# A streaming encoder trunk on one core: the query projection as Strassen products, turned tiles through DRAM, the residual inside the expert loop

### What does this kernel compute?

```python
x = layer_norm(DN_ALPHA * x + mix, ln1_g, ln1_b)
# memory_attend: 4 heads of 256, mk and mv are (256, 1024) per group
q = (x @ wq).reshape(L, 4, 256)
p = softmax(q k^T * 256 ** -0.5);  o = (p v) @ wo
x = layer_norm(DN_ALPHA * x + o, ln2_g, ln2_b)
# hier_moe: top-1 of 4 groups, top-2 of the 8 experts in it, two gates per token
y[token] = sum of 2: gate * ((silu(x @ w_gate[e]) * (x @ w_up[e])) @ w_down[e])
x = layer_norm(DN_ALPHA * x + y, ln3_g, ln3_b)      # DN_ALPHA = 2 ** 0.25
```

### What does the change do?

- Query projection. Contraction, output columns and tokens are each split in two: weights in blocks a11, a12, a21, a22 (output half first, contraction half second), tokens in b11, b21, b12, b22 (first or second 264 tokens of a group of 528). A unit is two blocks of 128 output columns by one group of 528 tokens; there are eight units. Each takes seven products of four contraction blocks and 264 columns instead of eight. The sums of weights and tokens that go in are made by GpSimd, partly in place (`weight_combos`, `token_combos`), the sums of products that come out by VectorE (`query_sum`) after ScalarE has copied the first product to two places.
- Turned tiles. Tiles 0 to 6 of `x1` and of `x2` are no longer turned on TensorE. SP stores the normed tile, waits for it, and reads it back in four quarters; VectorE turns it by 32x32 blocks (`turn_tile`). Tiles 7 and 8 stay as they were. `x1` is loaded again from DRAM (`x1_again`), because the token sums lie in its place.
- Expert loop. The scaled row block is made by VectorE as gate * product + gathered input row; with gates divided by ALPHA / 2 the sum of a token's two rows then holds the residual. The gathered rows stay until then, in four buffers instead of two. The stores stay on ScalarE's queue, but for two of the four of the last two positions, which are on SP's.
- Tail. Both rows of a token are gathered plainly into two buffers. Tiles 1, 3, 5 and 7 are summed by TensorE (products with the identity), and ScalarE copies them out of PSUM with their sum; the others are summed by VectorE with their sum. The reload of `x2` and VectorE's sum with it are gone.

```diff
+            def query_product(n, i):
+                j, g = QUERY_UNITS[n]
+                a11, a12, s1, a22, s2, s3, s4 = query_weights(j)
+                b11, b21, t1, b22, t2, t3, t4 = query_tokens(g)
+                lhs, rhs = {1: (a11, b11), 2: (a12, b21), 6: (s2, t2), 7: (s3, t3), 4: (a22, t4), 5: (s1, t1),
+                            3: (s4, b22)}[i]
+                ps = free_banks(pe, ("QP", n, i), [products[0] % 6], "act" if i == 1 else "dve")
+                products[0] += 1
+                for k in range(4):
+                    last = mm(ps[:, 0:QT], lhs[:, k, :], rhs[:, k, :], start=(k == 0), stop=(k == 3))
...
+            for n, (j, g) in enumerate(QUERY_UNITS):
+                weights(pe, f"wq{j // 2}")
+                if n == 0:
+                    pe.wait_ge(x1_turned, 5)
+                elif n == 2:
+                    pe.wait_ge(x1_turned, BY_DMA)
+                    emptied(pe, ("X1T", NT - 1))
+                query_product(n, 1)
+                query_product(n, 2)
...
+                pe.wait_ge(x1_combined, 4 * g + 3)
+                pe.wait_ge(wq_combined, 4 * j + 3)
+                query_product(n, 6)
...
             for t in range(NT):
                 if t >= 2:
                     emptied(sp, ("YO", t - 2))
                 sp.dma_start(x_res[0:rows_of(t), t % 2, :], rows_in(t)).then_inc(res_loaded[t % 2], 16)
+                if t >= 2:
+                    u = t - 2
+                    sp.wait_ge(ln_ready, u + 1)
+                    sp.dma_start(x1_dram[u * P:(u + 1) * P, :], x1[:, u, :]).then_inc(x1_stored, 16)
+                    sp.wait_ge(x1_stored, 16 * (u + 1))
+                    if u >= 4:
+                        sp.wait_ge(x1_turned, u - 3)
+                    quarters_of(x1_dram, u, x1_quarters[:, u % 4], x1_back[u % 4])
...
+            sp.dma_start(x1[:, 0:BY_DMA, :], x1_dram.rearrange("(t p) n -> p t n", p=P)).then_inc(x1_again, 16)
...
-            sp.wait_ge(y_done, LAST_POS[NE - 3] + 1)
-            for i in range(2):
-                sp.dma_start(x1[:, 4 * i:4 * i + 4, :],
-                             x2_dram[4 * i * P:4 * (i + 1) * P, :].rearrange("(t p) n -> p t n", p=P)).then_inc(x2_back[i], 16)
...
+            def y_rows(p):
+                _, units, first_unit = POS[p]
+                slot = p % 4
+                dve.wait_ge(y_done, p + 1)
+                wait_count(dve, y_out[slot], 64 * (p // 4))
+                for a in range(units):
+                    u = first_unit + a
+                    last = STT(ye[slot][:, a, :], B_Y[p % 2][:, a * 256:(a + 1) * 256], gates[:, u:u + 1],
+                               xe[slot][:, a, :], ALU.mult, ALU.add)
+                last.then_inc(y_ready, 1)
...
+            for t in PE_SUMS:
+                pe.wait_ge(g_in[t], 32)
+                ps = pair_sum(t)
+                for c in range(2):
+                    for i, g in enumerate((g1, g2)):
+                        last = mm(ps[:, c * 512:(c + 1) * 512], ident, g[:, t, c * 512:(c + 1) * 512],
+                                  start=(i == 0), stop=(i == 1))
...
-            AHEAD = 3
-            for t in range(NT + AHEAD):
-                if t < NT:
-                    pair_row(t, 0)
-                if t >= AHEAD:
-                    pair_row(t - AHEAD, 1)
+            for t in range(NT):
+                for k in range(2):
+                    pair_row(t, k)
```

GpSimd's part for the query projection waits for tile 8's projection, then for the weights:

```diff
+            pool.wait_ge(x1_turned, 5)
+            pool.wait_ge(x1_stored, 16 * 5)
+            token_combos(0)
+            pool.wait_ge(pe_done, jobs[("YO", NT - 1)][0])
+            weights(pool, "wq0")
+            weight_combos(0)
+            emptied(pool, ("YO", NT - 1))
+            weight_combos(1)
```

More of the change, by code:

```diff
@@ L1 @@
+import math
 import numpy as np
@@ L804, in _ @@
                 out_half(t, False)
[L805 to L819 removed]
+            products = [0]
@@ L846, in _ @@
+            emptied(pe, ("QP", len(QUERY_UNITS) - 1, 3))
             emptied(pe, ("MKT", 1, 1))
@@ L1492, in _, with store_y @@
             A(vals[:, 4, :], vals[:, 4, :], ACT.Exp).then_inc(route_exped, 1)
-            B_Y = [psum[:, a * BANK:(a + 2) * BANK] for a in (4, 6)]
             gate_rows = [psum[:, a * BANK:a * BANK + NS * 256].rearrange("p (s m n) -> p s m n", m=2, n=P)[:, :, 0, :]
                          for a in (0, 2)]
-            def store_y(rows, slot, s, units=NS):
-                for q in range(4):
+            def store_y(rows, slot, s, units=NS, quarters=range(4)):
+                for q in quarters:
                     act.dma_start(rows[:, 256 * q:256 * q + 256].rearrange("(a t) n -> t a n", t=32),
@@ L1506, in y_rows @@
                 slot = p % 4
[L1507 to L1512 removed]
                 act.wait_ge(y_ready, p + 1)
[L1514 removed]
+                store_y(y_dram[32 * first_unit:32 * (first_unit + units), :], slot, y_out[slot], units,
+                        range(4) if p < NPOS - 2 else range(2))
             emptied(act, ("GT",))
@@ L1845, in _, with query_sum @@
                 norm_in(t, t, ("YO", t), 0)
-            for m in range(KD):
-                copy_job(("QP", m), thirds(qT[:, m, :]), banked(filled(dve, ("QP", m))))
+                if 1 <= t <= BY_DMA:
+                    u = t - 1
+                    if u == 0:
+                        for i in range(2):
+                            dve.wait_ge(state_out[i], 32 * HH // 2)
+                    dve.wait_ge(x1_back[u % 4], 64 * (u // 4 + 1))
+                    turn_tile(x1T[:, :, cols_of(u)], x1_quarters[:, u % 4]).then_inc(x1_turned, 1)
+            def query_sum(n, i, m, second, other, before_):
+                emptied(dve, ("QP", n, before_))
+                return TT(query_out(n, m, second), other, filled(dve, ("QP", n, i))[:, 0:QT], ALU.add)
+            for n in range(len(QUERY_UNITS)):
+                c11, c12, c21, c22 = (query_out(n, m, second) for m in range(2) for second in range(2))
+                take(query_sum(n, 2, 0, 0, c11, 1), ("QP", n, 2))
+                take(query_sum(n, 6, 0, 1, c12, 1), ("QP", n, 6))
+                take(query_sum(n, 7, 1, 1, c12, 6), ("QP", n, 7))
+                take(query_sum(n, 4, 1, 0, c22, 7), ("QP", n, 4))
+                query_sum(n, 5, 1, 1, c22, 4)
+                take(query_sum(n, 5, 0, 1, c12, 4), ("QP", n, 5))
+                take(query_sum(n, 3, 0, 1, c12, 5), ("QP", n, 3))
             lg = logits[:, :, 0:G]
@@ L2072, in spilled @@
                     V.transpose(hhT[:, b, a], hh[:, a, :].rearrange("p (d k) -> p k d", k=KE)).then_inc(o_h, 1)
+                if isinstance(j, int):
+                    dve.wait_ge(y_out[b], 64 * len(range(b, NPOS, 4)))
+                else:
+                    dve.wait_ge(o_out, 64 * j)
+                dve.wait_ge(o_gate, j + 1)
+                dve.wait_ge(o_dn, 2 * j + 2)
+                for a in range(NS):
+                    last = STT(ye[b][:, a, :], O_Y[:, a * 256:(a + 1) * 256], gate2[:, b, a:a + 1], xe[b][:, a, :],
+                               ALU.mult, ALU.add)
+                last.then_inc(o_y, 1)
             with dve.If(n_over > 0):
```

260 lines of the change are left out of this document (160 added, 100 removed).

### What did one profiled run look like?

How to read it: one execution, slowest core, us unless ns; L and a number is a source line. 1 busy time by engine, 2 the same in 40 slices (tenths; PEclk the granted TensorE clock), 3 DMA queues, 4 the chain that set the end, 5 groups by cost and what they waited for, 6 DMA issues and landing times. The chain is left out here.

```text
span 1779.3 us, 30493 instructions
## 1 busy us (share of the span) xinstructions
PE 1617.4 (91%) x13383; PEld 994.2 (56%) x13383; DVE 713.4 (40%) x1150; ACT 331.7 (19%) x761; POOL 171.9 (10%) x221
## 2 busy tenths in 40 slices
PE   7999999999999899999998999989989888879840
PEld 3564456656654555445665666665657655556520
DVE  3303567437562452333102443463433432333217
ACT  1332346311010442011001111100111010000106
POOL 0000000000110230000100000003111111111014
PEclk9999999999999999999999999978999999989975
DMA  8361030011110323314001001187999999999978
GB/s 220 107 204 49 1 110 36 1 48 48 59 48 5 122 82 123 138 36 145 12 36 48 24 24 59 72 346 302 421 420 422 421 420 421 423 420 423 422 278 243
DMA packets 75309, 321.93 MB, mean 181 GB/s; under 512 B 13721, under 2 KB 30233, under 8 KB 62625
## 3 DMA queue, kind: packets, MB, share of 16 engines
q1 hardware_dynamic: 52192, 277.77, 39.6%
q0 software_dynamic: 6720, 20.72, 3.8%
q10 hardware_dynamic: 16256, 21.37, 3.7%
HBM read 283.72 MB, written 36.11 MB: 180 GB/s over the span
## 5 line engine op out<-in xcount | busy, mean ns | idle before, releaser
L961 PE MATMUL psum<-arena 128*32 128x256 f32 x5376 | 318.8, 399 | 53.6 <-DMA arena<-in_moe_w_up 47.4
L961 PEld LDWEIGHTS psum<-arena 128*32 128x32 f32 x5376 | 204.2, 115 | 165.4 <-issue 82.4
L500 PE MATMUL psum<-arena 128*128 128x512 f32 x528 | 231.1, 596 | 12.3 <-DVE arena L1601 12.3
L1587 DVE COPY arena<-psum 128x512 f32<-128x512 f32 (+8 forms) x123 | 77.8, 633 | 316.4 <-PE psum L500 127.5
L485 PE MATMUL psum<-arena 128*128 128x352 f32 x624 | 185.3, 459 | 0.0
L500 PEld LDWEIGHTS psum<-arena 128*128 128x128 f32 x528 | 99.9, 191 | 131.7 <-issue 131.2
L975 PE MATMUL psum<-arena 128*32 128x256 f32 x2688 | 151.9, 379 | 3.2 <-issue 2.5
L485 PEld LDWEIGHTS psum<-arena 128*128 128x128 f32 x624 | 118.4, 190 | 65.1
L2226 POOL DMA_INDIRECT arena<-x_rows,consts x84 | 79.8, 950 | 703.5 <-DVE arena L2026 352.3
L2016 DVE TENSOR_SCALAR arena<-arena 128x256 f32<-128x256 f32 (+1 forms) x34 | 11.1, 325 | 315.6 <-ACT arena L1522 315.6
L1286 ACT ACTIVATE arena<-psum 128x128 f32<-128x128 f32 (+6 forms) x165 | 75.4, 460 | 298.5 <-PE psum L478 240.2
(11 more groups left out here) (295 smaller groups left out, 1646.8 us busy)
## 6 DMA issues: line engine op xcount, KB each, us to landing
arena<-in_moe_w_gate SPq DMA_DIRECT2D x32, 2048.0 KB, 31.1
arena<-in_moe_w_down SPq DMA_DIRECT2D x32, 2048.0 KB, 38.6
arena<-in_moe_w_up SPq DMA_DIRECT2D x32, 2048.0 KB, 36.1
arena<-in_w_in SPq DMA_DIRECT2D x6, 2048.0 KB, 8.9
y_blocks<-arena ACTq DMA_DIRECT2D x1, 9216.0 KB, 51.5
y_blocks<-arena ACTq DMA_DIRECT2D x64, 96.0 KB, 23.3
y_blocks<-arena ACTq DMA_DIRECT2D x72, 64.0 KB, 25.3
arena<-decay_rows SPq DMA_DIRECT2D x2, 2048.0 KB, 8.0
```

The source lines that it names most:

```text
L500: last = mm(ps[0:n, c * 512:(c + 1) * 512], lhs(k), rhs(k)[:, c * 512:(c + 1) * 512], start=(k == 0), stop=(k == KD - 1))
L961: last = mm(out, xeT[:, b, a, k, :], w[:, :, k, j * P:(j + 1) * P], start=(k == 0), stop=(k == KD - 1))
L1587: take(V.tensor_copy(out, src), key)
```

### What were the times without the change?

| what | us |
|---|---|
| runs | 1777.76, 1781.38, 4289.75 (median 1781.38) |
| the profiled execution | 1781.12 |
| its span, first to last instruction | 1779.3 |
| TensorE, VectorE, ScalarE, POOL busy | 1617.4, 713.4, 331.7, 171.9 |
| mean granted TensorE clock | 0.958 |

### What did the forecast say?

TensorE was taken to bound output projection through cross attention, weight bytes the expert loop, with the DMA also full in the tail. 6.2 + 9.9 + 5.8 + 0 + 1.4 + 4.1 = 27.4 off 1781.12 gave 1754 us, range 1741 to 1768.

### Did it help?

The edit saved 1.7% of the run time.

| | runs, us | median | ratio to before |
|---|---|---|---|
| before | 1776.74 to 4289.75, 4 runs | 1779.57 | |
| after | 1747.74 to 1750.21, 4 runs | 1749.29 | 0.9834 [0.9815, 0.9853] |
| after, on another chip | 1747.57 to 1751.84, 5 runs | 1750.21 | 0.9838 [0.9823, 0.9853] |

The ratio leaves the run of 4289.75 out. The profiled execution of the changed kernel took 1750.21 us, its span 1748.4.

What follows compares the result with a forecast made beforehand.

Steps and rivals of the forecast that it cites:

- Output projection, 6.2: Output projection: seven groups of turning products, 0.88 us each, leave TensorE; the store and read-back cost nothing; 6.2 us less.
- Query projection, 9.9: Query projection: seven products instead of eight, with waits of 5 us for wq0 and 0.6 for GpSimd sums; 9.9 us less.
- the 16% of my row: Query projection: GpSimd sums slow by 16% beside other work, so 0.6 us; the exclusion rule said up to 2.5 more.
- Cross attention, 5.8: Cross attention: seven turned groups leave TensorE, six saving 0.88 us each, the last less for VectorE's turn; 5.8 us less.
- Expert loop, 0: Expert loop: weight bytes bound it, so residual and gate moved to VectorE change nothing; bounds 1 us gained, 4 lost.
- Last store, 1.4: After the loop: the last store's four issues, 2.41 us, take half on two queues; 1.4 us less with the quieter DMA.
- Tail, 4.1: Tail: plain gathers at 317 GB/s, VectorE waiting for tiles 1 and 7; 50 us instead of 54.1, 4.1 less.
- the signs that I had set: Tail: some 50 us from first gather to end would show the forecast right, 45 or 55 wrong.
- the rival of the quicker gather: Tail: gathers quick enough for VectorE's pace with tile 1's wait only; tail 47, time 1751 us; chance 0.12.
- (b): Expert loop: VectorE becomes its bound, late turns starve the weight queue; loop 38 us longer, time 1792; chance 0.09.
- (c): Expert loop: its weights' start is fixed elsewhere, so only the tail's 5.5 us gain remains; time 1776; chance 0.07.
- (a): Query projection and tail: everything hides, no 5 us wait for wq0 and a tail of 45; time 1744; chance 0.20.

Runs made afterwards that it cites:

- experiment 1: Changed kernel with the first query weights (wq0) loaded earlier, ahead of tile 6's round trip and the memory values: 1745.49 us, ratio 0.9818.
- experiment 6: Changed kernel with the cross attention's normed tiles turned on TensorE again: all seven 1754.26 us, ratio 0.9871; tile 6 alone 1751.97 us, 0.9856.
- experiment 5: Changed kernel with one more VectorE reduction, result unused, at every position of the expert loop: 1752.24 us, ratio 0.9859.
- experiment 3: Changed kernel with the reload of eight normed tiles (4.2 MB) after the last weights put back, data unused: 1751.14 us, ratio 0.9862.
- before_plain: The kernel of experiment 4: the kernel before the change, its second gathers plain instead of adding: 1771.23 us in one run.
- wq0_early: The kernel of experiment 1: changed kernel with the first query weights loaded earlier: 1745.49 us, ratio 0.9818.
- Experiment 4: Kernel before the change with its second tail gathers plain instead of adding, each token's first row left out: 1771.23 us in one run.

### Where the prediction was right, and where not

The forecast was 27.4 us less; the two profiles show 30.9 and 29.2. That the sum came so near is in part luck: in the first profile the last store and the tail gave 6.6 us more than their terms, the query projection and the cross attention 4.2 less, and the sum had neither. The terms, with both profiles:

- **Output projection, 6.2:** 7.0 and 6.2. Right, and the quarters' round trip was hidden as forecast.
- **Query projection, 9.9:** 8.7 and 8.1. The wait for wq0 was 4.64 and 4.19 where I took 5, the products 0.445 each. What the term lacked is that TensorE came back from this wait at half clock, which I had priced in the tail and not here: 1.8 us on the first unit, 2.8 in the second profile. The 0.6 for GpSimd's sums did not appear, because the slow products covered them; experiment 1 shows what stands behind. The Trainium skill (SBUF — State Buffer, section "Who interferes with whom") has a VectorE instruction with two SBUF inputs and a GpSimd instruction that reads SBUF exclude each other. The trace agrees: 1.28 became 2.17 to 2.35 on VectorE, and 1.27 became 1.93 to 2.28 on GpSimd, so each waited out most of the other. It cost nothing as the kernel stood, where it fell on sums that the first unit does not need, and is 1.5 of the 1.89 us once the weights come early; the 16% of my row was too little.
- **Cross attention, 5.8:** 2.8 and 3.2. This step failed: I counted the groups that leave TensorE and a wait for VectorE's turn, and took the rest of the stage as fixed. The groups did go, 6.2 us of them. The turn cost nothing in the first profile and 0.19 in the second; but a group had covered VectorE's copy of the weighted values, and TensorE now waits 0.7 us more for that. The rest went to a lower clock, by 2.0 us in the routing in the first profile and by 2.6 ahead of the first output projection in the second (experiment 6). It is not those two profiles alone: in the eight that leave this stage as the change made it, it took 253.8 to 255.8 us, against 258.6 and 258.2 in the two that leave it as it was before, 2.5 to 4.8 less. Why the clock falls in one place in one execution and in another in the next no run settles.
- **Expert loop, 0:** -0.3 and -0.7. Right. The point from which I let VectorE decide was too low: in experiment 5 its part of a two-block position was some 11.7 us by my figures (8, 1.4 and 2.26), over the 10.4 that I took, it worked 60% of the time, and the loop did not change.
- **Last store, 1.4:** 3.7 and 3.6. Mis-sized: the reload that I called worth nothing in the loop was worth 2.3 us behind it (experiment 3). What remains, 1.4, is what I gave to the two queues, but no run tried that part by itself, and in before_plain the old store, on one queue and with the reload, took 6.8 us instead of 8.2, as long as the new one with the reload. What the two queues are worth stays open.
- **Tail, 4.1:** 8.4 and 8.4. Mis-sized through one rate. I took 317 GB/s for plain gathers from a window in which four gathers ran up; the changed kernel's ran up too, in windows of 176, 304 and 373 GB/s, and then moved 409 to 412. Up to tile 1 the steps came as worked out: first sum +6.7 (+7.8), VectorE going on at +19.5 (+19). The second wait, for tile 7, was not there, because its rows came at +28.9 instead of +35: that is 3.1 us. Another 1.6 is that VectorE's last 20 operations took 23.9 instead of 25.5. The wait can come back: wq0_early has it, 4.34 us, where tile 7 was summed mostly at half clock. By the signs that I had set, a tail of 45.7 is nearer to the 45 that I called wrong than to 50. This is the rival of the quicker gather (tail 47). The Trainium skill's 436 GB/s (DMA: Bandwidth & Descriptors, section "Anatomy of one DMA — SWDGE (gpsimd) path") is 6% above what the windows show, my 317 a quarter below. Experiment 4 shows that most of what kept the kernel before slow here was the adding.

The rivals: (b) and (c) are ruled out by the loop's length and by the first gate product's earlier start; of (a), the tail came and the wait for wq0 did not go.

### What carries over to other kernels?

Work taken from a bound engine is worth its time only if that engine is not left waiting just after: look for the first wait behind the removed work, and for a wait that the removed work had covered, and price the half clock behind it too. A transfer that bounds no loop can still stand ahead of the loop's last store, on which everything behind depends. An adding gather is not a plain gather with a sum for free: with full DMA engines, two plain ones and a sum elsewhere were quicker. When a sum of terms comes out near the time, look at each term: here two misses covered two others.

### What did the runs show of the hardware?

- Indirect gathers of 512 KB, every second one adding, moved 247 to 282 GB/s in windows with the DMA engines at a share of 1.01 to 1.08; with all of them plain, in the same program and order, 308 to 400 GB/s at 0.99 to 1.02.
- After 4.64 us without work TensorE's granted clock stood at 0.63 and 0.81 in the next two windows of 3 us, after 4.19 us in the second profile at 0.50 and 0.50; after 1.44 us in wq0_early it stayed at 1.00.
- GpSimd's sums of two inputs of 512 columns take 1.27 us alone and 1.93 to 2.28 beside VectorE's normalising steps, which themselves go from 1.28 to 2.17 or 2.35.
